# Trial bits of a top-k search formed one step earlier, two of ScalarE's counts and the differential scores moved ahead

### What is the reference?

```python
def att_queries(qc, qd, qi, wi, qpos, kc, vc, kd, vd, ki, kpos, lam, lam_init, g_c, n_sel):
    mask = kpos[None, :] <= qpos[:, None]
    s = jnp.einsum('bqhcd,bshcd->bhcqs', qc, kc2).astype(f32) * DC ** -0.5
    p = jax.nn.softmax(jnp.where(mask, s, -jnp.inf), axis=-1)
    a = p[:, :, 0] - lam * p[:, :, 1]
    oc = jnp.einsum('bhqs,bshe->bqhe', a.astype(vc.dtype), vc)
    oc = (rms_norm(oc, g_c) * (1.0 - lam_init)).reshape(B_, Tq, H_C * 2 * DC)
    sc = jnp.einsum('bqhd,bsd->bqhs', qi, ki).astype(f32) * D_IDX ** -0.5
    score = jnp.einsum('bqh,bqhs->bqs', wi.astype(f32) * H_I ** -0.5, jax.nn.relu(sc))
    _, idx = lax.top_k(jnp.where(mask, score, -jnp.inf), n_sel)
    ...
    pd = jax.nn.softmax(jnp.where(valid[:, :, None, :], sd, -jnp.inf), axis=-1)
    od = jnp.einsum('bqhn,bqnd->bqhd', pd.astype(vs.dtype), vs).reshape(B_, Tq, H_D * DH_D)
```

### What was edited?

VectorE forms the trial of the next bit as soon as a bit is decided, at the end of a search step, and no longer at the start of the next one. ScalarE counts two of its three tiles (all three in a stacked step) at the head of a step, ahead of a differential head's exponentials, and the third where all three were. TensorE issues a differential head's scores one step ahead, as it did for the sparse heads: behind the transposes, or, where the step carries a part of the samples' work, behind that part and ahead of the values. In the stacked step the second maximum moves behind the search.

```diff
--- before.py
+++ after.py
@@ -1889,7 +1889,9 @@
 
         def early(j):
 
-            return 0 < j < len(steps) and min(steps[j][1], steps[j - 1][1]) >= 4
+            if not 0 < j < len(steps) or (steps[j][1] < 4) != (steps[j - 1][1] < 4):
+                return False
+            return steps[j][1] >= 4 or not stacked(steps[j][0])
 
         SETS = (range(0, NI - 2), range(NI - 2, NI))
         BITS_AT = {k: [(0, k)] for k in range(len(BITS))}
@@ -2330,11 +2332,13 @@
                     part_turn(*TURN_AT[i])
                 if i in SCORE_AT:
                     part_scores(u_no[("part",) + SCORE_AT[i] + (0,)])
+                if ahead and fills(i) and steps[i][1] < 4:
+                    head_scores(*steps[i + 1])
                 if i:
                     if i > SAMPLE_FROM:
                         pe.wait_ge(total_read, min(i - SAMPLE_FROM, len(BITS) + 1))
                     values(*steps[i - 1])
-                if ahead and fills(i):
+                if ahead and fills(i) and steps[i][1] >= 4:
                     head_scores(*steps[i + 1])
                 for m, part in OUT_AT.get(i, []):
                     outputs(m, part)
@@ -2457,10 +2461,11 @@
                 nc.scalar.activation(o_t[:, 4 * part:4 * part + 4, first(m):first(m) + r], src[:, :, 0:r],
                                      ACT.Copy).then_inc(placed, 1)
 
-            def count_below(k):
+            def count_below(k, which):
 
                 act.wait_ge(minus_ready, k)
-                for x, i in enumerate(by_act):
+                for x in which:
+                    i = by_act[x]
                     m = indexed_tiles[i]
                     if x or k > 1:
                         act.wait_ge(act_counted, len(by_act) * (k - 1) + x)
@@ -2472,13 +2477,16 @@
             for n in relus:
                 index(n)
             for i in range(len(steps) + 1):
+                ahead = len(by_act) - (0 if i < len(steps) and stacked(steps[i][0]) else 1)
+                if 0 < i < len(BITS):
+                    count_below(i, range(ahead))
                 if i < len(steps) and steps[i][1] < 4:
                     for n in head_units(*steps[i]):
                         softmax(n)
                 if i:
                     head_out(*steps[i - 1])
                 if 0 < i < len(BITS):
-                    count_below(i)
+                    count_below(i, range(ahead, len(by_act)))
                 if i < len(steps) and steps[i][1] >= 4:
                     for n in head_units(*steps[i]):
                         softmax(n)
@@ -2599,10 +2607,6 @@
 
                 c = slice(SETS[g].start, SETS[g].stop)
                 best, trial, ok = (cells[:, x, c] for x in range(3))
-                if k:
-                    link(nc.vector.tensor_scalar(trial, best, 1 << BITS[k], None, ALU.bitwise_xor))
-                    if g == 0:
-                        nc.vector.tensor_scalar(minus[:, 0, c], trial.bitcast(F32), -APART, None, ALU.mult).then_inc(minus_ready, 1)
                 for i in SETS[g]:
                     r, x = rows[i]
                     if k and i in by_act:
@@ -2617,6 +2621,10 @@
                         dve.wait_ge(act_counted, len(by_act) * k)
                     link(nc.vector.tensor_tensor(ok, count[:, 0, c], enough[:, c], ALU.is_ge))
                     link(nc.vector.copy_predicated(best, ok.bitcast(U32), trial))
+                if k + 1 < len(BITS):
+                    link(nc.vector.tensor_scalar(trial, best, 1 << BITS[k + 1], None, ALU.bitwise_xor))
+                    if g == 0:
+                        nc.vector.tensor_scalar(minus[:, 0, c], trial.bitcast(F32), -APART, None, ALU.mult).then_inc(minus_ready, 1)
 
             total = ps_o[:, 1, 256:257]
             sbest, strial, sok = (cells[:, x, NI:NI + 1] for x in range(3))
@@ -2741,7 +2749,7 @@
             for i in range(len(steps) + 8):
                 if i < len(steps):
                     m, hd = steps[i]
-                    for n in head_units(m, hd):
+                    for n in head_units(m, hd)[0:1 if stacked(m) else 2]:
                         maximum(n)
                 k = i - SAMPLE_FROM
                 if 0 < k <= len(BITS):
@@ -2757,6 +2765,8 @@
                 if i in MATCH_AT:
                     match(MATCH_AT[i])
                 if i < len(steps):
+                    for n in head_units(m, hd)[1:] if stacked(m) else []:
+                        maximum(n)
                     mix(m, hd)
                 for g, k in BITS_AT.get(i, [])[1:]:
                     search(g, k)
```

### What did one profiled run look like?

How to read it: one execution, slowest core, us unless ns; L and a number is a source line. 1 busy time by engine, 2 the same in 40 slices (tenths; PEclk the granted TensorE clock), 3 DMA queues, 4 the chain that set the end, 5 groups by cost and what they waited for, 6 DMA issues and landing times. The chain is left out here.

```text
span 3770.0 us, 51609 instructions
## 1 busy us (share of the span) xinstructions
PE 3325.8 (88%) x18042; PEld 2755.6 (73%) x18042; DVE 1918.2 (51%) x3381; ACT 1137.0 (30%) x2040; POOL 964.2 (26%) x922
## 2 busy tenths in 40 slices
PE   4988999977899999999799866676869899999998
PEld 2767776655799999888677723433548799999886
DVE  4255552223755555354454765879816655554343
ACT  3222222222511111243321246763535211111332
POOL 0000000002344444333111222121434344443342
PEclk7999999987999999999899966977979899999999
DMA  2101111103411111355321114475336211111454
GB/s 92 34 24 35 35 35 35 35 12 102 149 53 45 46 47 45 91 158 161 99 71 39 34 41 138 160 255 173 101 95 195 69 45 45 47 46 47 145 173 127
DMA packets 156851, 318.38 MB, mean 84 GB/s; under 512 B 24757, under 2 KB 77030, under 8 KB 156666
## 3 DMA queue, kind: packets, MB, share of 16 engines
q1 hardware_dynamic: 132218, 261.22, 22.1%
q0 software_dynamic: 16384, 44.06, 3.6%
q10 hardware_dynamic: 8064, 10.77, 0.9%
HBM read 287.49 MB, written 28.47 MB: 84 GB/s over the span
## 5 line engine op out<-in xcount | busy, mean ns | idle before, releaser
L226 PE MATMUL ps_up<-h,up_w 128*128 128x384 f32 (+1 forms) x6336 | 1043.7, 327 | 16.1 <-POOL up_w L1388 15.5
L226 PEld LDWEIGHTS ps_up<-h,up_w 128*128 128x128 f32 x6336 | 1040.5, 190 | 17.3 <-issue 17.1
L1386 POOL TENSOR_TENSOR up_w<-up_w,f_one 128x1024 fp32r<-128x1024 f32 x84 | 201.3, 2397 | 544.1 <-PE ps_up L226 534.7
L57 PE MATMUL d_psy<-d_w,d_l 128*128 128x512 f32 x780 | 304.0, 390 | 0.0
L59 PE MATMUL d_psy<-d_w,d_l 128*128 128x512 f32 x780 | 303.5, 389 | 0.0
L58 PE MATMUL d_psy<-d_w,d_l 128*128 128x512 f32 x780 | 303.5, 389 | 0.0
L846 PE MATMUL r_psp<-h_t,r_w 128*128 128x384 f32 (+1 forms) x768 | 253.2, 485 | 29.9 <-ACT r_q L1034 20.5
L850 PE MATMUL r_psp<-r_w,h_t 128*128 128x256 f32 (+1 forms) x1152 | 264.6, 382 | 0.0
L419 POOL CAST r_l<-mix_t 128x384 fp32r<-128x384 f32 (+1 forms) x24 | 15.0, 623 | 944.3 <-issue 893.4
L846 PEld LDWEIGHTS r_psp<-h_t,r_w 128*128 128x128 f32 x768 | 148.4, 198 | 119.5 <-ACT r_q L1034 22.4
L850 PEld LDWEIGHTS r_psp<-r_w,h_t 128*128 128x128 f32 (+1 forms) x1152 | 204.5, 183 | 36.5 <-issue 0.3
(11 more groups left out here) (479 smaller groups left out, 5663.9 us busy)
## 6 DMA issues: line engine op xcount, KB each, us to landing
up_w<-in_w_up SPq DMA_DIRECT2D x88, 512.0 KB, 3.5
down_stage<-in_w_down SPq DMA_DIRECT2D x68, 512.0 KB, 3.6
d_w<-in_w_down SPq DMA_DIRECT2D x64, 512.0 KB, 3.6
r_w<-in_w_rec SPq DMA_DIRECT2D x16, 1024.0 KB, 6.1
a_ring<-in_pool_ck POOLq DMA_DIRECT2D x64, 256.0 KB, 4.7
a_ring<-in_pool_ck SPq DMA_DIRECT2D x64, 256.0 KB, 4.7
a_ring<-in_pool_cv SPq DMA_DIRECT2D x64, 256.0 KB, 4.6
a_ring<-in_pool_cv POOLq DMA_DIRECT2D x64, 256.0 KB, 4.9
```

Of the source, the lines that this page charges most:

```text
L57: pe.matmul(out, lhs[0], rhs[0], start=first, stop=False)
L226: mm = pe.matmul(out, w2[:, two, i // 2, k, :], h[i % 2][:, k], start=(n == 0), stop=(n == PARTS - 1))
L1386: nc.gpsimd.tensor_tensor(w2[:, two, 0], w_sb[:], one[:].unsqueeze(1).to_broadcast([P, KD, P]), ALU.mult).then_inc(high_done, 1)
```

### How long did it take before?

| | before |
|---|---|
| time, median of 3 (lowest to highest) | 3774.19 us (3771.68 to 3780.28) |
| profiled execution, its time | 3771.67 us |
| its span in the trace | 3770.0 us |
| TensorE matmuls busy | 3325.8 us (88%) |
| VectorE busy | 1918.2 us (51%) |
| ScalarE busy | 1137.0 us (30%) |
| GpSimd busy | 964.2 us (26%) |
| search of the first five tiles, first to last count of ScalarE | 2236.7 to 2543.1 us |
| TensorE / VectorE / ScalarE busy in 2330 to 2440 us | 78.5 / 89.4 / 82.7 of 110 us |

### What was expected?

It took a VectorE-ScalarE loop to bound the search stage, with VectorE waiting 44.4 us for counts. Terms -28 - 4 - 2 + 14 = -20 us, shaded to -16 us, gave 3758 us, range 3738 to 3774 us.

### What happened to the run time?

The edit cost 0.69% of the run time.

The changed kernel is slower: 3799.05 us as the median of 6 runs (3791.57 to 3803.68), against 3773.32 us for the kernel before, measured beside it (6 runs); the ratio is 1.0069, with a 95% interval of 1.0056 to 1.0081.

A forecast was written before the change was run, and what follows sets the result against it.

The forecast's parts named there:

- the gains against this: Search stage and behind it: 28 us from 22 other steps, 4 us from the stacked step, 2 us from earlier scores.
- The loss in the wide sample-carrying steps: Wide differential steps with a sample's scores: turn of about 11.8 us; loss 1 to 2 us in about 9 steps, 14 us.
- The gain of 1.3 us in each of 22 other steps: The other 22 steps of the search should gain 1.3 us each, about 28 us.
- The mechanism behind this term: Search stage: VectorE's 44.4 us wait for counts mostly goes, as two counts fill ScalarE's wait for the maxima.
- The stacked step's 4 us: Stacked step: perhaps 4 us more gain, since its counts no longer follow its late exponentials.
- The 2 us of earlier scores behind the search: Last differential steps, behind the search: earlier scores give an estimated 2 us.
- The strongest way to the other side: All 20 differential search steps: ScalarE's in-order wait costs 3 us each, ending about 3783 us; slower by over 0.2%: chance 0.09.

### Why was the prediction wrong?

It forecast 3758 us, a gain of 15 us, and the kernel lost 26 us. Two terms of its sum failed. It put the cost of the scores ahead of the values at 14 us, and turning that order back saved 35 us. And it put the gains against this at 34 us, 32 of them from the trial and the counts, and with the early scores taken out these two brought 10 us.

In what follows a step is one head of one tile of queries. ScalarE's output copy takes the head's product with the values out of PSUM; there are 66 of these copies, 0 to 65, and a turn is the time from one to the next. The sample copy takes a sample's scores out of PSUM, and so frees the region in which the next head's scores are made. The first six of the eight wide turns from copy 8 to copy 16 have such a copy.

**Main cause of the outcome.** In steps that carry a sample's part, TensorE now issues the next head's scores ahead of the values of the last head. Those scores wait for the sample copy, and the values, whose inputs are ready, stand behind them. ScalarE's output copy waits for the values, and everything that ScalarE does next stands behind that copy. With only this order turned, the kernel took 3763.85 us instead of 3799 us, and the eight wide turns, which had grown from 87.6 to 108.1 us, took 89.5 us. With the counts put back behind the exponentials instead, it took 3795.16 us; with the maxima freed from the output copy, 3798.47 us; with both, 3793.1 us. So neither the counts ahead nor the maxima's wait is needed for the loss, the order is. In one wide turn the copy of the map, the last input of the values, ended at 2360.20; TensorE sat idle for 0.60 us ahead of the scores, which began at 2362.10, the values began at 2364.15, and ScalarE was idle for 4.24 us until its output copy at 2366.19. The Trainium skill, "PSUM — Partial Sum Buffer", section "Engine vs sequencer instructions", says that matmuls start and complete in program order and that ScalarE's queue is strictly first in, first out; the trace agrees, as TensorE did not take the ready values in these 0.60 us.

**The loss in the wide sample-carrying steps: right mechanism, wrong size.** The prediction described this loop and put it at 1 to 2 us a step, 14 us for some nine steps. The eight wide turns lost 20.6 us, 2.6 us each. It summed the new turn to 11.8 us; one such turn measured 14.8 us: 1.8 us from output copy to the first count, with a table load in it, 2.4 us for two counts, 1.3 us for a second table load, 2.2 us for two exponentials, 1.0 us for the copies, 1.5 us to the sample copy, 0.5 us to the scores, 2.05 us for the scores, 2.0 us for the values. The table loads (1.28 us each) were named but not put into the turn; three of the eight turns have such a pair. ScalarE's wait for the sample's scores (0.56 us here) was left out. And TensorE's durations were taken from rows at the full clock: in the eight turns 96 score matmuls (of heads one step later) took 20.3 us instead of 15.3 us, as four of eight heads' scores ran at a granted clock of 0.50 where seven of eight had 1.00 before.

**The gain of 1.3 us in each of 22 other steps, 28 us: failed.** This was the step that turned the sign. Up to copy 8, ahead of the wide turns, the stage lost 8.1 us. From copy 16 to copy 31 it gained 5.7 us, where 15 turns at 1.3 us would be 20 us. In part this is again the order: with the scores behind the values the same 15 turns gained 15.7 us. The rest was missing without the order too: with no early scores at all these 15 turns gained 15.1 us, 1.0 us each, but the stretch up to copy 16 lost 1.9 us, and the kernel ended only 10 us below the one before.

The mechanism behind this term was half right. The prediction took VectorE's wait for the counts, 44.4 us, as the bound of the stage, and said that counts would fill ScalarE's wait for the maxima. In the changed kernel the wait for the counts fell only to 32.9 us. With the early scores taken out both waits did shrink, but for little gain. These are the waits of the search stage before:

```profile
ACT a_p L2392 <- DVE a_stat L2696: 66.1, 23, 7.6
...
DVE a_stat L2696 <- PE a_pss L2137: 22.2, 8, 10.1
...
ACT a_o L2431 <- PE a_pso L2248: 3.7, 6, 2.0
```

and with the trial at a bit's end and the counts ahead, but no early scores (2243 to 2537 us):

```profile
DVE a_stat L2702 <- PE a_pss L2137: 39.2, 11, 16.1
ACT a_o L2433 <- PE a_pso L2248: 29.2, 21, 3.7
...
ACT a_p L2394 <- DVE a_stat L2702: 11.1, 9, 5.5
DVE a_cells L2620 <- ACT a_run L2471: 10.1, 10, 3.1
```

The wait for the counts fell by 34 us (44.4 to 10.1) and the wait for the maxima by 55 us, for 10 us of the kernel's time. In their place VectorE's maxima wait longer for TensorE's scores, and ScalarE's output copy for TensorE's values. So by these waits the loop does not lie on VectorE and ScalarE alone, as the prediction had it; it runs through TensorE too. Two things hold TensorE in the turns where the gain is missing.

The first is a transfer. In the turn from copy 4 to copy 5 TensorE takes a sample's index keys, which a DMA brings; before, and with no early scores:

```profile
2283.72 1.93 PE L2150 MATMUL a_pss<-a_ring,new_qix 64*32 64x512 f32 x8 [4.85 <-DMA a_ring<-in_pool_ik]
```

```profile
2293.65 1.93 PE L2150 MATMUL a_pss<-a_ring,new_qix 64*32 64x512 f32 x8 [8.99 <-DMA a_ring<-in_pool_ik]
```

Counted from ScalarE's last copy of the input projection, with which the stage starts, these matmuls began at 118.5 us before and at 120.1 us with no early scores, when the keys were in. The four turns ahead of it had become 3.7 us shorter; TensorE's wait for the keys grew by 4.1 us and took that back. The prediction has no term for this wait, and no run changed the transfer.

The second is a region of PSUM. The exponentials also release the region in which TensorE makes the sample's scores. The next turn shows it, in the timeline before:

```profile
2291.91 0.47 ACT L2392 ACTIVATE a_p<-a_pss,a_stat 128x256 f32<-128x256 f32 x1
...
2292.53 1.93 PE L2167 MATMUL a_pss<-ki_t,a_wsel 128*32 128x512 f32 x4 [1.75 <-ACT a_p L2392]
```

and after:

```profile
2293.82 1.14 ACT L2473 ACTIVATE a_run<-a_score,a_minus 16x1040 bf16<-16x1040 f32 x1
...
2296.24 1.28 ACT L2396 ACT_TABLE_LOAD   x1
...
2297.53 0.47 ACT L2396 ACTIVATE a_p<-a_pss,a_stat 128x256 f32<-128x256 f32 x1
...
2298.15 1.93 PE L2169 MATMUL a_pss<-ki_t,a_wsel 128*32 128x512 f32 x4 [5.74 <-ACT a_p L2396]
```

Two counts now stand ahead of the exponentials, and TensorE waits 5.74 us for them instead of 1.75 us; with the counts put back it waits 3.42 us. The turn around this step took 11.2 us instead of 8.0 us, 8.75 us with the counts put back, and 11.3 us with the counts ahead and the scores behind the values. So in this turn it is the counts. That these two account for all of the missing gain was not shown by a run of its own.

**The stacked step's 4 us: not there.** The stacked step holds the last tile's four heads at once. The turn into it (output copies 6 to 7) went from 20.1 to 20.8 us. With the scores behind the values it took 18.1 us, and with them ahead but the counts and the second maximum put back 23.8 us: the counts and the maximum do help here by about 3 us, and the order takes it away.

**The 2 us of earlier scores behind the search: not seen.** From copy 31 to copy 65 the changed kernel took 259.2 us against 257.7 us before. Without the early scores it was 261.3 us, so they may bring some 2 us there, but single executions do not show a difference of this size.

**The strongest way to the other side named the right wait, but not its size or place.** It had ScalarE's in-order wait for scores and values cost 3 us in all 20 differential steps, with 3783 us as the end. That figure does not follow from its own terms: 60 us against gains of 28, 4 and 2 us would end at about 3800 us. That the kernel ended at 3799 us is no proof of it, as the gains did not come and the loss did not lie in all 20 steps: 20.6 us of it lay in eight turns, and the turns from copy 16 to copy 31 gained.

### What carries over to other kernels?

Before work is issued earlier on an in-order engine, ask what it waits for and what is pushed behind that wait: here scores with an unmet wait, put ahead of values with none, made the values' reader late and with it all that this reader does next. A wait that shrinks is worth only what the loop around it gives back: here 34 us less wait for the counts was worth 10 us. An engine's idle time can be filled for free only if nobody waits for what it does next; here ScalarE's exponentials also gave back a buffer. Time gained ahead of a wait for a transfer goes into that wait unless the transfer comes earlier too; here 3.7 us did. A part of a change that frees a wait may be worth keeping alone: without the early differential scores the rest of this change took 3761.05 us against 3770.72 us.

### What did the runs show of the hardware that was not expected?

The granted clock was lower in the longer loop. In the changed kernel TensorE idles 4.96 us for the exponentials and then takes the sample's scores, the next head's scores and the values. The table by stretches over one such turn (stretch, its length, busy us and count of matmuls, weight loads, VectorE, ScalarE and GpSimd, granted clock, DMA share, GB/s), the sample's scores first, then the head's scores, then the values:

```profile
2372.90:2377.10 4.20, 3.64 (x32) 1.38 (x32) 1.04 (x7) 3.26 (x8) 0.00 (x0) 0.50 0.00 0
2377.10:2380.50 3.40, 3.31 (x13) 2.03 (x14) 2.54 (x6) 0.00 (x0) 1.43 (x3) 0.50 0.56 170
2380.50:2383.20 2.70, 2.70 (x23) 2.70 (x22) 0.00 (x0) 0.09 (x1) 0.77 (x2) 0.81 0.98 307
```

The same head's scores in the kernel before:

```profile
2364.51:2366.29 1.78, 1.78 (x13) 1.25 (x14) 1.64 (x5) 0.60 (x2) 0.90 (x2) 1.00 0.90 297
```

At 0.50, which is 1.2 of 2.4 GHz, the head's scores take 3.3 us; at 1.00 they took 1.8 us. Here the wait was paid twice, once as idle time and once in the matmuls behind it. The Trainium skill, "TensorE: Matmul & The Clock Gate", section "Part 1: The HAM clock gate", says that an idle TensorE goes to the lower clock; the trace agrees, with the 4.96 us of idle time ahead of these matmuls. The idle time alone does not settle it: one turn earlier TensorE had idled 4.97 us, the sample's scores ran at 0.57, and the clock was back at 1.00 for the head's scores. Why it stayed down in the next turn no run shows.

A change of ScalarE's table cost 1.28 us and hardly more: the load at 2351.80 ended at 2353.08, and the square root began at 2353.10. The sign function of the counts needed no load of its own, neither behind the square root (2353.21) nor behind exponentials and copies (2360.08).
